# Gathering two token tiles' expert results in two parts, the first while the last experts compute

### What does this kernel compute?

```python
top_p, top_i = lax.top_k(jax.nn.softmax(e_sel, axis=-1), TOP_K)
wts = top_p / jnp.sum(top_p, axis=-1, keepdims=True) * g_top[:, None]
expert_id = g_idx[:, None] * EXPERTS_PER_GROUP + top_i
gates = jnp.einsum('tk,tke->te', wts, jax.nn.one_hot(expert_id, N_EXPERTS, dtype=f32))
hg = jnp.einsum('td,edf->tef', t, w_gate)
hu = jnp.einsum('td,edf->tef', t, w_up)
hid = jax.nn.silu(hg) * hu * gates[:, :, None].astype(hg.dtype)
out = jnp.einsum('tef,efd->td', hid, w_down)
...
xp = xp + mp[5] * hier_moe(modulate(rmsnorm(xp, ln_ffn_g[layer]), mp[3], mp[4]), *moe_prm)
```

### What does the change do?

GpSimd issues the gathers of tiles 0 and 1 twice. The first pair runs inside the experts' phase, once the results of experts 0 to 29 have been stored and the weights of expert 31 have landed; it uses indices in which rows of experts 30, 31 and of overflow are put out of bounds, and rows out of bounds are skipped. The second pair, with only those rows, and the whole gathers of tiles 2 to 4 follow once all results are stored, still ahead of the phase's last barrier. The gathered tiles lie in the experts' slots for down weights that are free by then. Routing makes the two extra index tables with four VectorE instructions. In layer 0 the split of the first weight slot moves from the combine phase to the end of the experts' programs of ScalarE and VectorE, with its high part in another place in SBUF. One more block of 128 zero rows is written earlier, in the scan phase. The overflow experts use other slots.

```diff
...
 MAXQ = (T - 1) // CAP
 EPS = 1e-6
 BIG = 1.0e6
+EARLY_TILES = 2
+EARLY_EXPERTS = NE - 2
 NO_DECAY = -1.0e4
 
 
...
 
     begin = None
 
-    def add_upper(self, ctx):
-
-        self.hi = [self.k.sb(f"{self.name}_hi{b}", [P, self.kt, 256], F32R, ctx=ctx) for b in range(2)]
+    def add_upper_at(self, at):
+
+        assert at % 32 == 0
+        self.hi = [self.k.nc.alloc_sbuf_tensor_at(f"{self.name}_hi{b}", [P, self.kt, 256], F32R,
+                                                  offset=at + b * self.kt * 1024) for b in range(2)]
+        self.upper_at = at
 
     def aim(self, w):
 
...
                 conv.states_may_come(sp)
                 sp.dma_start(sst[:, :, :], io["ssm_state"]).then_inc(s["sload"], 16)
                 sp.wait_ge(s["zeroed"], 1)
-                for i in range(NE * CAP, NBLK * CAP, P):
+                for i in range(EARLY_EXPERTS * CAP, NBLK * CAP, P):
                     sp.dma_start(k.y_rows[i:i + P, :].rearrange("p (c f) -> p c f", c=4),
                                  zeros[:, :].unsqueeze(1).to_broadcast([P, 4, 256])).then_inc(s["stored"], 16)
                 for g in range(2):
...
         self.layer = layer
         self.tok = k.sb(f"route{layer}_tok", [CAP, NBLK], I32, ctx=ctx)
         self.slot = k.sb(f"route{layer}_slot", [P, 2, TT], I32, ctx=ctx)
+        self.slot_early = k.sb(f"route{layer}_slot_early", [P, 2, EARLY_TILES], I32, ctx=ctx)
+        self.slot_late = k.sb(f"route{layer}_slot_late", [P, 2, EARLY_TILES], I32, ctx=ctx)
         self.weight = k.sb(f"route{layer}_weight", [P, 2, TT], ctx=ctx)
         self.more = k.sb(f"route{layer}_more", [1, 1 + OVB], I32, ctx=ctx)
         self.w = k.sb(f"route{layer}_w", [P, KT, 36], ctx=ctx)
...
                 step(V.tensor_tensor(t2[:, :, :], t2[:, :, :], g_top[:, :, :], ALU.mult))
                 for i in range(2):
                     own.did(V.tensor_tensor(r.weight[:, i, :], top[i][:, :, 0], t2[:, :, 0], ALU.mult))
+                edge, some = float(EARLY_EXPERTS * CAP), slice(0, EARLY_TILES)
+                for dst, compare in ((r.slot_early, ALU.is_ge), (r.slot_late, ALU.is_lt)):
+                    step(V.tensor_scalar(ov[:, :, some], rk[:, :, some], edge, BIG, compare, ALU.mult))
+                    step(V.tensor_tensor(dst[:, :, :], ov[:, :, some], rk[:, :, some], ALU.add))
                 step(V.tensor_tensor(cmp_o[:, :, :], block_id[0:1, 0:OVB].unsqueeze(2).to_broadcast([1, OVB, NE]),
                                      ovs[0:1, :].unsqueeze(1).to_broadcast([1, OVB, NE]), ALU.is_ge))
                 step(V.tensor_reduce(more_f[:, 1:1 + OVB].unsqueeze(2), cmp_o[:, :, :], AX_X, ALU.add))
...
     GU_SLOTS = 7
     LATE_AT = 229344 - 2 * KT * DE * 4
     FREE = 4
+    Y_AT = (4, 5, 1, 2, 3)
+    OVERFLOW_GU, OVERFLOW_DN = (0, 3), (0, 1)
     LAST_OF_FREE = FREE + (NE - 1 - FREE) // GU_SLOTS * GU_SLOTS
 
     def __init__(self, k, layer, ctx):
...
         self.hg = [both[b * CAP:(b + 1) * CAP, :] for b in range(2)]
         self.unit = [k.ident[b * CAP:(b + 1) * CAP, b * CAP:(b + 1) * CAP] for b in range(2)]
         self.got = [k.sem(f"ex{layer}_got{b}") for b in range(2)]
+        self.y = [k.nc.alloc_sbuf_tensor_at(f"ex{layer}_y{t}", [P, 2, D], F32, offset=k.offset[f"ex{layer}_dn{b}"])
+                  for t, b in enumerate(self.Y_AT)]
+        self.gathered = [k.sem(f"ex{layer}_gathered{t}") for t in range(TT)]
 
     def gather(self, r, n):
 
...
             for n in range(2, NE):
                 pool.wait_ge(done["tr"], n - 1)
                 ex.gather(r, n)
+            last = NE - 1
+            pool.wait_ge(ex.dn_ready[last % S], 16 * (last // S + 1))
+            for p in range(2):
+                pool.wait_ge(put[p], 32 * (EARLY_EXPERTS // 2))
+            for t in range(EARLY_TILES):
+                gather_results(t, r.slot_early[:, :, t:t + 1])
+
+        def gather_results(t, slot):
+            m = TOK[t][1]
+            for i in range(2):
+                nc.gpsimd.indirect_dma_start(out=ex.y[t][0:m, i, :], out_offset=None, in_=k.y_rows,
+                                             in_offset=bass.IndirectOffsetOnAxis(ap=slot[0:m, i, :], axis=0),
+                                             bounds_check=NBLK * CAP - 1, oob_is_err=False).then_inc(ex.gathered[t], 16)
+
+        def pool_results(pool):
+            for p in range(2):
+                pool.wait_ge(put[p], 32 * (NE // 2))
+            for t in range(TT):
+                if t < EARLY_TILES:
+                    pool.wait_ge(ex.gathered[t], 32)
+                    gather_results(t, r.slot_late[:, :, t:t + 1])
+                else:
+                    gather_results(t, r.slot[:, :, t:t + 1])
 
         def tensor_main(pe):
             def turn_tokens(n):
...
                 if n >= 1:
                     dve.wait_ge(done["y"], n)
                 nc.vector.tensor_copy(hid_t[:, :], ht_ps[:, :]).then_inc(done["ht"], 1)
+            if slots:
+                dve.wait_ge(k.w_hi[0], k.rounds + 1)
+                nc.vector.tensor_tensor(slots.lo[0][:, :, :], slots.raw[0][:, :, :], slots.hi[0][:, :, :], ALU.subtract)\
+                    .then_inc(k.w_lo[0], 1)
+                dve.wait_ge(k.w_lo[0], k.rounds + 1)
 
         def scalar_main(act):
             def keep_result(n):
...
                 if n >= 1:
                     keep_result(n - 1)
             keep_result(NE - 1)
+            if slots:
+                act.wait_ge(done["gu"], NE)
+                act.wait_ge(k.w_ready[0], 16 * (k.rounds + 1))
+                nc.scalar.activation(slots.hi[0][:, :, :], slots.raw[0][:, :, :], ACT.Copy).then_inc(k.w_hi[0], 1)
             for p in range(2):
                 act.wait_ge(put[p], 32 * (NE // 2))
 
...
             def _(pool):
                 pool_main(pool)
                 when_more(pool, more[4])
-
-
-def phase_combine(k, layer, r, h_hi=None, slots=None, buf=None, begun=None):
+                pool_results(pool)
+
+
+def phase_combine(k, layer, r, ex, h_hi=None, slots=None, buf=None, begun=None):
 
 
 
...
             bc2 = k.ps(nm + "bc", [P, 2, 512], ctx)
             stats = [k.ps(f"{nm}stat{i}", [P, 8], ctx) for i in range(2)]
         bc = bc2.rearrange("p a b -> p (a b)")
+        landed = lambda t: 64 if t < EARLY_TILES else 32
         FIRST, LAST = (slice(0, P), slice(0, 4)), (slice(0, TS), slice(4, 5))
 
         with nc.Block() as block:
...
             @block.gpsimd
             def _(pool):
                 for t, (a, m) in enumerate(TOK):
-                    for i in range(2):
-                        nc.gpsimd.indirect_dma_start(out=y[0:m, t, i, :], out_offset=None, in_=k.y_rows,
-                                                     in_offset=bass.IndirectOffsetOnAxis(ap=r.slot[0:m, i, t:t + 1],
-                                                                                         axis=0),
-                                                     bounds_check=NBLK * CAP - 1, oob_is_err=False).then_inc(gathered[t], 16)
-                for t, (a, m) in enumerate(TOK):
                     pool.wait_ge(s["squared"], t + 1)
                     nc.gpsimd.tensor_tensor(sq[:, t % 2, 0:4, 0:m], sq[:, t % 2, 0:4, 0:m], sq[:, t % 2, 4:8, 0:m], ALU.add)\
                       .then_inc(s["halved"], 1)
...
                     nc.gpsimd.tensor_tensor(sq[:, t % 2, 0:2, 0:m], sq[:, t % 2, 0:2, 0:m], sq[:, t % 2, 2:4, 0:m], ALU.add)\
                       .then_inc(s["folded"], 1)
                 for t in range(TT):
-                    pool.wait_ge(gathered[t], 32)
+                    pool.wait_ge(gathered[t], landed(t))
 
             @block.tensor
             def _(pe):
...
                     act.wait_ge(k.w_ready[b], 16 * (k.rounds + 1))
                     nc.scalar.activation(slots.hi[b][:, :, :], slots.raw[b][:, :, :], ACT.Copy).then_inc(k.w_hi[b], 1)
 
-                if slots:
-                    weight_high(0)
-
                 def square(t):
                     a, m = TOK[t]
                     act.wait_ge(s["res"], t + 1)
...
         ex = Experts(k, layer, c)
         if following is not None:
             slots = Slots(k, "sc", KT, following, ctx, both_at=k.offset[f"ex{layer}_gu{ex.FREE}"])
+            slots.add_upper_at(k.offset[f"ex{layer}_gu0"] + KT * T * 4)
 
         def ahead(sp, rows_read, count):
             r.load(k, sp)
...
```

More of the change, by code:

```diff
@@ L1656, in _ @@
                         out_ahead.load(sp)
-                sp.wait_ge(s["stored"], 16 * (1 + NB - out_ahead.KEPT + OVB * CAP // P))
+                sp.wait_ge(s["stored"], 16 * (1 + NB - out_ahead.KEPT + (NBLK - EARLY_EXPERTS) * CAP // P))
                 sp.wait_ge(conv.x_loaded, 16)
@@ L2973, in phase_experts @@
     nm = f"ex{layer}_"
-    S, G, MORE = ex.SLOTS, ex.GU_SLOTS, 4
+    S, G, MORE = ex.SLOTS, ex.GU_SLOTS, len(ex.OVERFLOW_GU)
     with ExitStack() as ctx:
@@ L3132, in pool_program @@
                                                  bounds_check=T - 1, oob_is_err=False).then_inc(g[n % 2], 16)
```

(40 more changed lines are left out.)

### What did one profiled run look like?

The page is one execution under the profiler, slowest core; times in us unless marked ns, Lnnn a source line. Parts: engine busy times, 40 slices in busy tenths (PEclk is TensorE's granted clock), DMA queues, the critical chain, the costliest instruction groups (busy, mean ns, idle before and its releaser), DMA issues. The chain is left out here.

```text
span 1717.6 us, 25168 instructions
## 1 busy us (share of the span) xinstructions
PE 1441.5 (84%) x10151; PEld 1054.9 (61%) x10151; DVE 644.4 (38%) x1268; ACT 458.5 (27%) x801; POOL 229.3 (13%) x394
## 2 busy tenths in 40 slices
PE   4999889878879878799489988838999849998873
PEld 1999644456669533699355544428999826555443
DVE  3322266553336565832611111144256451111114
ACT  3211255532224632510311110132124230111012
POOL 0000033310002333000111110050000011111004
PEclk8999899989989877899689999958999869999995
DMA  7222596739942501420999999941323299999984
GB/s 302 74 76 97 209 361 261 254 113 373 374 156 74 201 1 61 147 99 1 398 380 386 381 386 398 391 140 50 97 76 102 76 406 384 384 385 390 387 317 158
DMA packets 133592, 399.72 MB, mean 233 GB/s; under 512 B 15842, under 2 KB 67682, under 8 KB 110690
## 3 DMA queue, kind: packets, MB, share of 16 engines
q1 hardware_dynamic: 114370, 359.01, 55.4%
q10 hardware_dynamic: 11488, 21.24, 3.4%
q0 software_dynamic: 7616, 17.84, 3.3%
HBM read 368.72 MB, written 37.19 MB: 236 GB/s over the span
## 5 line engine op out<-in xcount | busy, mean ns | idle before, releaser
L3030 PE MATMUL ex_gups<-ex_gu,ex_he 128*64 128x256 f32 x1536 | 188.4, 401 | 31.8 <-DMA ex_gu<-in_moe_w_up 28.8
L3030 PEld LDWEIGHTS ex_gups<-ex_gu,ex_he 128*64 128x64 f32 x1536 | 113.2, 144 | 92.4 <-DMA ex_gu<-in_moe_w_up 32.1
L3075 DVE TENSOR_TENSOR ex_hid<-ex_sg,ex_gups 128x128 f32<-128x128 f32 x64 | 18.4, 288 | 290.1 <-ACT ex_sg L3099 290.1
L3048 PE MATMUL ex_yps<-ex_dn,ex_hid_t 128*64 128x512 f32 x512 | 123.9, 604 | 0.9 <-DMA ex_dn<-in_moe_w_down 0.4
L2939 POOL DMA_INDIRECT ex_hg<-h_rows,route_tok x64 | 60.2, 941 | 418.2 <-PE ex_trps L3020 409.4
L225 PE MATMUL sc_ps<-h_hi,sc_hi 128*128 128x272 f32 x352 | 101.7, 289 | 0.5 <-PEq L3272 0.5
L225 PE MATMUL sc_ps<-hT_r,sc_hi 128*128 128x272 f32 x352 | 100.9, 287 | 0.0
L225 PE MATMUL sc_ps<-h_hi,sc_w_r 128*128 128x272 f32 x352 | 100.7, 286 | 0.0
L3099 ACT ACTIVATE ex_sg<-ex_gups 128x128 f32<-128x128 f32 x64 | 17.8, 278 | 273.0 <-PE ex_gups L3030 273.0
L3089 ACT ACTIVATE ex_yo<-ex_yps 128x512 f32<-128x512 f32 x64 | 38.2, 597 | 184.7 <-PE ex_yps L3048 184.7
L3068 DVE COPY ex_he<-ex_trps 128x512 f32<-128x512 f32 x64 | 44.3, 692 | 65.2 <-PE ex_trps L3020 65.2
(11 more groups left out here) (539 smaller groups left out, 3397.4 us busy)
## 6 DMA issues: line engine op xcount, KB each, us to landing
ex_dn<-in_moe_w_down SPq DMA_DIRECT2D x64, 1024.0 KB, 26.8
ex_gu<-in_moe_w_gate SPq DMA_DIRECT2D x48, 1024.0 KB, 25.1
ex_gu<-in_moe_w_up SPq DMA_DIRECT2D x48, 1024.0 KB, 27.1
ada_rest_w<-in_ada_w SPq DMA_DIRECT2D x40, 1024.0 KB, 6.5
as_pages<-in_cache_kT SPq DMA_DIRECT2D x32, 512.0 KB, 6.5
as_pages<-in_cache_v SPq DMA_DIRECT2D x32, 512.0 KB, 5.6
y_rows<-ex_yo ACTq DMA_DIRECT2D x128, 128.0 KB, 7.0
qkv_w<-in_mix_w_in SPq DMA_DIRECT2D x12, 1024.0 KB, 4.9
```

What stands on the lines that cost most here:

```text
L3030: last = nc.tensor.matmul(gu_ps[64 * q:64 * q + 64, :, :], he[n % 2][:, j, :], ex.gu[n % G][:, :, j, q * P:(q + 1) * P], start=(j == 0), s ...
L3048: last = nc.tensor.matmul(y_ps[n % 2][64 * c:64 * c + 64, :], hid_t[:, m * CAP:(m + 1) * CAP], ex.dn[n % S][:, m, c * 512:(c + 1) * 512], ...
L3075: nc.vector.tensor_tensor(hid[:, :], sg[:, :], gu_ps[:, 1, :], ALU.mult).then_inc(done["hid"], 1)
```

### What were the times without the change?

| what | value |
|---|---|
| median of three runs (lowest to highest) | 1717.81 us (1715.22 to 1718.83) |
| span of the profiled execution, its own time | 1717.6 us |
| PE busy | 1441.5 us (84%) |
| DVE busy | 644.4 us (38%) |
| ACT busy | 458.5 us (27%) |
| POOL busy | 229.3 us (13%) |
| HBM traffic over the span | 236 GB/s |

### Did it help?

New time over old: 1.0186, so slower.

The change made the kernel slower: 1754.13 us median (1750.82 to 1754.74, four runs) against 1717.14 us, a ratio of 1.0186 [1.0154, 1.0219]. Measured again later on another chip the ratio was 1.0147 [1.0113, 1.0182]. Ratios in this text are estimates over all runs with a 95% interval in brackets; they lie up to 0.3% from the quotient of two medians, which is 1.0215 here.

What follows compares the result with a forecast made beforehand. Latency, not an engine, was taken to bound the kernel between last expert and next phase. Gains of 2 x 2 + 2 = 6 us, less store delay and routing, net about 4.5: 1713.3 us, range 1709.5 to 1718.

Steps and rivals of the forecast that it cites:

- The gathers start without the barrier: End of each layer: gathers start about 1 us earlier per layer, estimated out of 4.9 us from store to gather.
- The early gathers delay the last stores: End of each layer: four early gathers move about 2 MB while the last stores land, delaying the last put up to 0.5 us.
- The strongest way to the other side: Early gathers hold up last stores and layer 0's first weights; barrier 3 to 4 us later per layer, about 1720 us.
- The first tile's nearly empty gathers land about 1 us sooner: After the last stores, each layer: the first tile's gathers land about 1 us sooner, so VectorE's chain begins earlier.
- the split of the first weights leaves the gather phase: Layer 0: a gather of 3.00 us beside VectorE's 2.29 us subtraction loses its 2.0 us over the usual.
- Four more VectorE instructions in the routing: Routing, each layer: four small added VectorE instructions cost perhaps 0.3 us of path.

### Why was the prediction wrong?

The prediction was 1713.3 us, faster by 4.5, with a chance of 0.09 for slower. Measured were 1754.13 us against 1717.14, slower by 37: the direction was wrong and not only the size.

**The main cause: the experts' phase ends in a barrier that waits for a drain of GpSimd's queue, and the change puts ten gathers ahead of that drain.** The drain is the instruction that closes GpSimd's program in that phase. In layer 1 the drain ran 13.1 us (12.9 in layer 0), through the issue of the last gathers and until after they had landed, and the barrier came 26.2 us behind the issue of the last stores, where it had been 4.1. The changed kernel stood at 1.0147 to 1.0186 of the kernel before, in two measurements. With that drain alone left out it took 1727.66 us, 1.0024 [0.9999, 1.0050] of the kernel before; with the ten gathers put behind the barrier again and all else kept it took 1733.78 us, 1.0060 of it.

Point by point:

- *"The gathers start without the barrier, about 1 us earlier per layer."* This is the step that failed: the prediction put at nothing what the barrier would wait for once the gathers stood ahead of it. I followed the gathers and not those who use them: scaling, merging and residuals stand behind the barrier, and the barrier waits for GpSimd as for every engine. Before the change the gathers flowed beside the work on the earlier tiles; after it the last tile's gather had to land before the first tile could be touched. From the landing of the last stores to the barrier it became 18.9 us in layer 0 and 18.6 in layer 1, in place of 0.2 and 0.3. Behind the barrier all data lay ready, and the chain from there to the end of the fourth tile's residual was 9.4 and 7.2 us shorter. With the stores' delay below counted in, the way from the issue of the last stores to that residual is 26.8 us longer over the two layers (87.1 against 60.3), out of 35.0 us between the two traces. The other 8 lie outside these stretches and stay open; 2.9 of them had come up before layer 0's routing begins, a point that the eight traces of all kernels reach between 8.0 us earlier and 7.7 later than the kernel before.
- *The early gathers delay the last stores by up to 0.5 us per layer.* Mis-sized: the last stores took 2.6 and 3.8 us longer to land, and without the early gathers they landed as quickly as before (3.3 us in layer 1). So the gathers behind them did not even start earlier, but 7.5 and 7.6 us after the last stores' issue, where it had been 5.9 and 4.9.
- *The strongest way to the other side, early gathers that bring the barrier 3 to 4 us later, about 1720 us.* This delay happened, but it was the smaller of two: with the early gathers alone taken out the kernel still took 1743.51 us, 1.0107 of the kernel before, and once the drain was out, taking them out as well left the ratio where it was (1.0023 against 1.0024), though the way through the two layer ends was 4.6 us shorter in the trace.
- *The first tile's nearly empty gathers land about 1 us sooner.* Right in direction and more than that, 2.6 us to landing in place of 5.5, but useless in the changed kernel, where the tile lay waiting for the barrier. With the gathers behind the barrier the first tile was scaled 2.4 us sooner after the first gather, but the end of the fourth tile's residual in layer 1 came only 0.2 us sooner after the barrier: the later tiles waited for the whole gathers that follow the four small ones.
- *In layer 0 the split of the first weights leaves the gather phase, 2.0 us.* Right as a mechanism: the 3.00 us gather is gone. With the gathers behind the barrier, the stretch from the barrier to the fourth residual was 3.0 us shorter in layer 0 and 0.2 in layer 1, which has no such split; the split was not moved alone in any run. With the drain in front of it the changed kernel could not use it.
- *Four more VectorE instructions in the routing cost 0.3 us of path.* They cost none: from VectorE's first routing instruction to its copy of the first expert's tokens it was 33.8 us before (829.6 to 863.4) and 33.7 after (832.5 to 866.2) in layer 0.

No run showed the predicted gain: even with the drain out, the kernel was not faster than the kernel before.

Could it have been seen beforehand? Yes, in the trace of before: the closing line of the experts' phase held a drain of 8.57 us on GpSimd's queue, from the last gather of tokens on, which was over 25 us ahead of the barrier. The change's own diff puts the gathers into the program that this drain closes.

A gather's row must not be read as its landing: the changed kernel's last gather has a row of 0.91 us that ends at 1712.72, its data landed 4.9 us after the row's start, at 1716.7, and the drain behind it lasted until 1718.62. The Trainium skill says so in "Perfetto Trace Analysis", section "DMA Instruction — SWDGE (GPSIMD)": the recorded end is that of the descriptor generation, not of the data's movement. This trace agrees, by the 4.9 us.

### What carries over to other kernels?

Before work is moved ahead of a barrier, look at what the barrier waits for and at who uses the result: if the users stay behind it and it waits for a drain, an asynchronous operation moved in front of it turns from one that overlaps them into one that they all wait for. Look for drains in the trace even where they cost nothing, because the next gather put in front of them pays for them. Splitting a gather into an early and a late half doubled its issues (0.99 us of GpSimd each here, however few rows were in bounds) and put the early half's traffic in the way of the last stores, which landed 2.6 and 3.8 us later.

### What did the runs show of the hardware that was not expected?

The drain of GpSimd's queue ends after its gathers have landed: 5.9 us after the last issue's end behind whole gathers (1712.72 to 1718.62), and with only the four small gathers of the last experts ahead of it 3.4 us (1695.10 to 1698.52). Over all the traces with the drain, in both layers, it ended 1.3 to 1.9 us after the last gather ahead of it had landed, while that gather took 2.7 to 7.9 us to land. With the drain left out of the changed kernel, GpSimd's queue reached the barrier at 1691.3 with six of its ten gathers not yet begun, so this barrier by itself did not hold back for what the engine had only queued. The Trainium skill, "Perfetto Trace Analysis", section "Sequencer Loop", says that a sequencer reads the next instruction and, if it is one for its engine, pushes it into that engine's queue, where it waits for its semaphores. These times agree with it.

A gather whose rows are nearly all out of bounds took GpSimd 0.99 us, as long as a whole one, and landed in 2.6 us in place of 5.5.

Wherever a gather and VectorE's subtraction over 128x2048 ran at the same time, the gather was stretched, and it ended 0.87 to 0.90 us after the subtraction, however long before the subtraction's end it had begun. In the kernel before it took 3.00 us beside the subtraction (1128.54 to 1131.54, the subtraction until 1130.67). With neither drain nor early gathers, layer 0 showed it again, 2.17 us in place of 0.99, and with the early gathers alone taken out once more, 1.71 us:

```profile
1124.39 2.29 DVE L3113 TENSOR_TENSOR sc_w_r<-sc_w,sc_hi 128x2048 fp32r<-128x2048 f32 x1 [6.00 <-ACT sc_hi L3140]
1125.41 2.17 POOL L3031 DMA_INDIRECT ex_y<-y_rows,route_slot  x1 [33.23 <-DMA y_rows<-ex_yo]
```

```profile
1132.03 2.29 DVE L3113 TENSOR_TENSOR sc_w_r<-sc_w,sc_hi 128x2048 fp32r<-128x2048 f32 x1 [6.14 <-ACT sc_hi L3140]
1133.51 1.71 POOL L3031 DMA_INDIRECT ex_y<-y_rows,route_slot  x1 [32.88 <-DMA y_rows<-ex_yo]
```
